# Two blocks on eight cores: one split buffer fewer and two load slots more for the own part's weights

### Which function is being tuned?

```python
def reference(...):
    x = first_block(x, c, positions, ...)      # adaptive norm, projections, retention and sparse attention, w_out
    return second_block(x, mem_2, ...)

def second_block(x, mem, ...):
    mem_n = rmsnorm_2(mem, g_mem)
    h = rmsnorm_2(x, g_mix)
    proj = h @ w_in
    (c_b, c_c, c_x, q, k, v, q_m, g1, g2, g3) = jnp.split(proj, cuts, axis=-1)
    y_conv = c_b * causal_dwconv3(c_c * c_x, conv_w, conv_b)
    y_moba = moba_attention(qh, kh, vh)
    y_mem = memory_cross_attention(q_m, mem_n, w_mem_kv, memq_gain, memk_gain)
    merged = (jax.nn.sigmoid(g1 + bg1) * (y_conv @ w_br_conv)
              + jax.nn.sigmoid(g2 + bg2) * (y_moba @ w_br_moba)
              + jax.nn.sigmoid(g3 + bg3) * (y_mem @ w_br_mem))
    x = x + merged @ w_o
    h2 = rmsnorm_2(x, g_ffn)
    a, b = jnp.split(h2 @ w_up, 2, axis=-1)
    a = causal_dwconv3(a, ffn_conv_w, ffn_conv_b)
    x = x + (jax.nn.silu(a) * b) @ w_down
    return x
```

### Which lines change?

Of the five double buffers (high and low) for split units in the own part the fifth, in `a_hi[:, 4:8]` and `a_lo[:, 4:8]`, is given up. It was used for units up to number 29 of the own part. Units are split three ahead in place of four (two ahead from unit 58 on, as before). The same memory becomes two more raw slots, 12 and 13, which join the ring at the start of the own part and may be loaded from the end of the memory's value projection on (`last_mem`). The ring of raw slots thus has 6, later 7, 8 and 10 slots where it had 4, 5, 6 and 8.

```diff
-LAST_FIFTH = 29
-
-SPLIT_AHEAD = 4
+SPLIT_AHEAD = 3
...
+LATE_SLOTS = [12, 13]
...
-    ring = [2, 3, 1 - pl.raw_slot[-1], pl.raw_slot[-1]]
+    ring = [2, 3, *LATE_SLOTS, 1 - pl.raw_slot[-1], pl.raw_slot[-1]]
...
     w = pl.w_slot[-1]
-    ring = [1 - w, 2, w, 3, 4]
+    ring = [1 - w, 2, w, 3]
...
-        if ring[0] == 4 and u - o > LAST_FIFTH:
-            ring = ring[1:]
         pl.w_slot.append(ring[0])
         ring = ring[1:] + ring[:1]
...
+        hi_at = nc.sbuf_base
         a_hi = sb("a_hi", [P, 16, S], F32R)
+        lo_at = nc.sbuf_base
         a_lo = sb("a_lo", [P, 16, S], F32R)
+
+        late = [nc.alloc_sbuf_tensor_at(f"late{i}", [P, 2048], F32, offset=at + 4 * S * 4)
+                for i, at in enumerate((hi_at, lo_at))]
...
+        raw_ring += [halves(v[:]) for v in late]
...
-        hi_ring = [w_hi[:, 0], w_hi[:, 1], a_hi[:, 8:12], a_hi[:, 12:16], a_hi[:, 4:8]]
-        lo_ring = [w_lo[:, 0], w_lo[:, 1], a_lo[:, 8:12], a_lo[:, 12:16], a_lo[:, 4:8]]
+        hi_ring = [w_hi[:, 0], w_hi[:, 1], a_hi[:, 8:12], a_hi[:, 12:16]]
+        lo_ring = [w_lo[:, 0], w_lo[:, 1], a_lo[:, 8:12], a_lo[:, 12:16]]
...
-        raw_in = [sem(f"raw_in{i}") for i in range(12)]
+        raw_in = [sem(f"raw_in{i}") for i in range(14)]
...
-                    if r > 8:
+                    if r in HIDDEN_SLOTS:
 
                         sp.wait_ge(ada_used, r)
+                    elif r in LATE_SLOTS and p is None:
+                        wait_beat(sp, last_mem)
```

### What did one profiled run look like?

How to read it: one execution, slowest core, us unless ns; L and a number is a source line. 1 busy time by engine, 2 the same in 40 slices (tenths; PEclk the granted TensorE clock), 3 DMA queues, 4 the chain that set the end, 5 groups by cost and what they waited for, 6 DMA issues and landing times.

```text
span 735.2 us, 9754 instructions; the slowest of 8 cores (722.2 to 735.2 us)
## 1 busy us (share of the span) xinstructions
PE 659.0 (90%) x3425; PEld 484.2 (66%) x3425; DVE 472.2 (64%) x946; ACT 361.7 (49%) x630; POOL 28.9 (4%) x22
## 2 busy tenths in 40 slices
PE   0488899898989899999999999899987999899987
PEld 0377887687878787877788887788644556453432
DVE  2687681357665557545766549755699779854472
ACT  2775320352355445543133858443858677463341
POOL 0000020041000000000000221000000000000000
PEclk9988888687899999999999999999999999999999
DMA  8995853111010101010115546546588759989994
GB/s 248 343 337 212 229 172 103 70 57 58 2 58 1 57 2 58 1 58 2 57 58 211 191 143 211 172 185 235 211 287 277 265 177 328 335 326 342 337 337 179
DMA packets 22862, 127.38 MB, mean 173 GB/s; under 512 B 2944, under 2 KB 3200, under 8 KB 11168
## 3 DMA queue, kind: packets, MB, share of 16 engines
q1 hardware_dynamic: 18992, 115.56, 45.8%
q10 hardware_dynamic: 3536, 10.94, 4.4%
q0 software_dynamic: 288, 0.28, 0.1%
HBM read 123.36 MB, written 2.36 MB: 171 GB/s over the span
## 4 chain that ended last, share of the span: by engine, by line
PE 63%; DVE 18%; ACT 8%; issue 6%; DMA 4%; ACTq 0%; DVEq 0%; SPq 0%
PE pj L1205 37%; PE po L1452 5%; DMA raw<-in_weights 4%; DVE w_lo L916 4%; DVE a_lo L916 3%; PE pt L1407 2%; PE sc L1188 2%; PE pj L1188 2%; ACT w_hi L1497 2%; PE pt L1356 1%; PE sc L1294 1%; PE sc L1272 1%; PE po L1151 1%; PE sc L1291 1%; DVE arena L1872 1%
## 5 line engine op out<-in xcount | busy, mean ns | idle before, releaser
L1205 PE MATMUL pj<-w_hi,a_hi 128*128 128x512 f32 (+2 forms) x492 | 207.0, 421 | 6.4 <-DVE a_lo L1884 5.0
L1205 PE MATMUL pj<-w_hi,a_lo 128*128 128x512 f32 (+2 forms) x492 | 196.9, 400 | 0.0
L1205 PE MATMUL pj<-w_lo,a_hi 128*128 128x512 f32 (+2 forms) x492 | 196.2, 399 | 0.0
L916 DVE TENSOR_TENSOR w_lo<-raw,w_hi 128x1024 fp32r<-128x1024 f32 x70 | 84.6, 1239 | 59.9 <-ACT w_hi L1497 58.6
L1205 PEld LDWEIGHTS pj<-w_hi,a_hi 128*128 128x128 f32 (+1 forms) x492 | 94.4, 192 | 30.2 <-issue 7.5
L1205 PEld LDWEIGHTS pj<-w_hi,a_lo 128*128 128x128 f32 (+1 forms) x492 | 93.9, 191 | 23.6
L1205 PEld LDWEIGHTS pj<-w_lo,a_hi 128*128 128x128 f32 (+1 forms) x492 | 94.5, 192 | 17.2
L1497 ACT ACTIVATE w_hi<-raw 128x1024 fp32r<-128x1024 f32 x70 | 71.5, 1054 | 49.3 <-DMA raw<-in_weights 27.3
L1452 PE MATMUL po<-arena 128*128 128x64 f32 (+2 forms) x400 | 51.0, 271 | 10.0 <-DVE arena L2137 6.2
L1452 PEld LDWEIGHTS po<-arena 128*128 128x128 f32 (+1 forms) x400 | 46.9, 185 | 15.0 <-DVE arena L2137 10.1
L2061 DVE TENSOR_REDUCE nmax<-sc 128x1 f32<-128x512 f32 (+5 forms) x76 | 36.1, 503 | 27.9 <-PE sc L1300 24.8
(11 more groups left out here) (266 smaller groups left out, 902.2 us busy)
## 6 DMA issues: line engine op xcount, KB each, us to landing
raw<-in_weights SPq DMA_DIRECT2D x49, 1024.0 KB, 6.4
arena<-in_weights SPq DMA_DIRECT2D x48, 1024.0 KB, 11.5
arena<-in_ada_t SPq DMA_DIRECT2D x12, 1024.0 KB, 20.6
arena<-in_x ACTq DMA_DIRECT2D x4, 512.0 KB, 13.2
arena<-in_x ACTq DMA_DIRECT2D x1, 2048.0 KB, 10.8
x_rows<-arena ACTq DMA_DIRECT2D x4, 512.0 KB, 3.6
arena<-in_mem ACTq DMA_DIRECT2D x1, 1024.0 KB, 9.4
arena<-in_b_gate ACTq DMA_DIRECT2D x6, 136.0 KB
```

What stands on the lines that cost most here:

```text
L916: return V.tensor_tensor(lo[:, z].rearrange("p k n -> p (k n)"), raw_ring[pl.raw_slot[u]][:, half], hi[:, z].rearrange("p k n -> p (k n)") ...
L1205: mm = pe.matmul(dst, st[x], mv[y], start=b["first"] and i == 0 and z == 0, stop=b["last"] and i == last and z == 2)
```

### How fast was the old version?

| | |
|---|---|
| median of 3 runs | 736.04 us (734.26 to 742.45) |
| the profiled execution | 737.07 us |
| its span, slowest core (core 5) | 735.2 us |
| spans of all cores | 722.2 to 735.2 us |
| TensorE busy, share of the span | 659.0 us, 90% |
| VectorE busy | 472.2 us, 64% |
| ScalarE busy | 361.7 us, 49% |
| DMA traffic | 127.38 MB, mean 173 GB/s |
| granted clock of core 5 | 0.948 |

### What was predicted before the run?

Transfers were taken as the limit from about 620 us on, VectorE in 540:560 and 620:640. The sum was 736.04 - 2.5 + 1 = 734.5 us, 8 in 10 between 728.5 and 740.5 us, within 1% at 0.81.

### Did it help?

Run time went down by 0.56%.

| | before | after |
|---|---|---|
| median of 18 runs each, side by side | 733.85 us | 729.89 us |
| ratio, 95% interval | | 0.9944 (0.9919 to 0.9969) |
| the profiled execution | 737.07 us | 728.06 us |
| its span, slowest core | 735.2 us (core 5) | 726.1 us (core 1) |
| granted clock of that core | 0.948 | 0.976 |

What follows compares the result with a forecast made beforehand.

Steps and rivals of the forecast that it cites:

- the two terms of the sum: Own part: 2.5 us gained at the end by earlier transfers, and 1 us lost by a smaller split reserve on VectorE.
- The transfers limit the end of the own part: Own part from about 620 us on: queues need about 3.1 us per unit, against TensorE 2.77 us and VectorE 2.36 us.
- the loads were never the wait before 690 us: Before 690 us no wait was for loads, so a large gain was not in sight.
- The transfers come about one unit, 3.1 us, sooner: Two slots more, each held one unit longer, leave one unit's lead before 620 us; end transfers come some 3 us sooner.
- Only what TensorE loses at the end can be had, 2.5 us: In 700:720 TensorE loses 3.15 us, 0.97 us of it before a late split; 2.5 us counted as gained.
- One unit of reserve less costs 1 us: VectorE-bound stretches 540:560 and 620:640: one split unit less puts up to 2.36 us back in the second; 1 us lost.
- the way to the other side: Rival: the reserve drains in both VectorE-bound stretches, costing 2 x 2.36 us; earlier transfers give back only 1 us; 739.8 us.

### Why was the prediction right in its direction and small in its size?

The forecast was 734.5 us from 736.04 us, 1.5 us gained, between 728.5 and 740.5 us and within 1%. The change gained 4.0 us by the medians of 18 runs (733.85 to 729.89 us, ratio 0.9944, 0.9919 to 0.9969), which lies in that range. The range is 12 us wide, eight times the gain that was forecast, so that it held says little; of the two terms of the sum one had the wrong sign and the other rested on a lead of the transfers that was less than half of the measured one.

The main cause is the two load slots. With the whole change but the slots the own part took 221.4 us, with them 216.5 us, where it was 220.1 us before; the kernel without them took 0.9994 (0.9947 to 1.0042) of the time before. With the slots added only from unit 28 on it took 1.0032 (1.0007 to 1.0058), an own part of 221.0 us; so they have to be there early. With the slots in the ring only up to unit 27 it was 218.3 us, half of the gain; so they have to stay. The part of the change that was not the slots, splitting three ahead, moved TensorE ahead too, but by itself gave nothing at the end: 221.0 us, ratio 1.0017 (0.9978 to 1.0056).

- **The transfers limit the end of the own part: right.** In the kernel before, ScalarE waited 4.13 and 1.21 us for units 54 and 55 to land, and a lead of TensorE of 1.0 us at unit 53, made by three ahead alone, was 0.3 us at unit 55 and a loss of 0.9 us at unit 59. With the slots no split waits for a transfer. That the loads were never the wait before 690 us is not quite so: in the kernel before, ScalarE waited 1.53 us for the landing of unit 11, 24.5 us into the own part of core 1, and 1.12 us for that of unit 49. A stretch with the queue full moved 342 GB/s; the Trainium skill, page "DMA: Bandwidth & Descriptors", section "Specifications", has about 358 GB/s as the limit of memory for one core, and by that rule the trace agrees over such stretches, with 342 GB/s at a share of 0.99; single slices of less than 4 us in the kernel before reach 415 GB/s, above it.
- **The transfers come about one unit, 3.1 us, sooner: mis-sized.** They came 7.4 us sooner (unit 59 landed at 188.0 us in place of 195.4). The prediction counted one unit of net lead at the pace of the queue, 3.1 us. But a lead is won where the loads wait for slots, and there a slot is worth the time in which the engines use up one unit. In units 15 to 18 TensorE needed 86.4 - 68.1 = 18.3 us for three units, 6.1 us each. The load of unit 24 was issued 62.6 us into the own part with the two slots and 74.8 us with everything but them, 12.2 us apart, which is twice 6.1 us; it landed 80.3 - 69.0 = 11.3 us sooner. Splitting three ahead in place of four, which holds each slot one unit longer, put it 3.3 us later. Put into the ring only from unit 28 on, where the queue is full, the same two slots brought unit 59 in only 0.2 us sooner than without them (197.3 against 197.5 us).
- **Only what TensorE loses at the end can be had, 2.5 us: about right.** From unit 53 to unit 59 TensorE's gain grew from 1.7 to 3.6 us, by 1.9 us, although the transfers had 7.4 us of lead: no split waits for them any more, and TensorE's own work is then the limit.
- **One unit of reserve less costs 1 us: wrong, in sign.** With three ahead in both, five split buffers and four gave TensorE the same times within 0.2 us up to unit 57. And for TensorE three ahead isn't a loss, nor is the larger loss seen that was named as the way to the other side, 2 x 2.36 us for a reserve that drains. Right behind the start of the own part VectorE is the limit, and one unit's split, 2.36 us, moves from before a step that TensorE waits for (a convolution) to behind it. TensorE's wait for it shrank from 1.86 to 0.20 us, and unit 9 ended 3.4 us sooner with only that constant changed. In the full change the wait is gone and unit 9 ended 3.8 us sooner; 2.1 us of this are given back up to unit 53, where 1.7 us are left. One place of this is seen: behind unit 9 TensorE's wait grew from 1.33 to 2.91 us on core 1. That the rest goes because the split has still to be done while VectorE stays the limit is argued, not shown. The prediction read a split that comes later as a smaller reserve, and didn't ask what VectorE does in its place.

So the gain of 3.6 us in the own part is 1.7 us of lead at unit 53 and 1.9 us behind it. The 1.7 us count only because the transfers no longer take them back: with three ahead and no slots the lead of 1.0 us ended as a loss of 0.9 us. That loss is not clear of noise, as the cores of one trace differ by up to 3.8 us in their own part (217.9 to 221.7 us). The opposite case, the slots with splitting four ahead, was not tried, since the slots lie in the memory of the fifth split buffer; how much of the 3.6 us the slots would bring without the new spacing is open.

### What carries over to other kernels?

In this kernel a load slot more was worth the time in which one unit is used up, not the time in which one is moved, and only in the stretch where the loads wait for a slot; add it before the queue is full and keep it, or the lead isn't there when the queue becomes the limit. On an engine with its work in order, preparing buffers further ahead puts that work in front of steps that others wait for: where that engine is the limit, a reserve can be too large. A gain of one engine has to be followed to the next limit, here the landing of the weights, before it is added to a sum.

### What did the runs show of the hardware?

A wait of 1.86 us on TensorE, in which 2.26 us passed from one start to the next (528.47 to 530.73 us, core 1 of the kernel before), came with a slow stretch behind it, on six of the eight cores. Before it the 128x512 matmuls of 68 rows began 0.23 us apart; after it, from 531.52 us on, they began 0.43 us apart for some 3 us, the granted clock at the lower of its two levels (1.2 and 2.4 GHz). The mean granted clock of 520:540 on that core was 0.91. With splits three ahead alone unit 9 ended 3.4 us sooner, where the wait itself was 1.86 us. The slow stretch wasn't saved for good: in the full change it stands at the end of the wait of 2.91 us that follows unit 9 and behind it, on all eight cores (starts 0.43 us apart from 540.40 us on, core 1). Nor does every such wait bring one: on the same core of the kernel before, the waits of 1.33 us (541.04 us) and of 2.74 us (546.99 us) were followed by the full clock, with a mean of 1.00 in 540:560. Which waits bring it is open. The Trainium skill, page "TensorE: Matmul & The Clock Gate", section "Wait — 56ns, not 53.3ns?", has 426.7 ns from start to start for 512 columns at the lower level and 215.7 ns at the full one; by that rule the trace agrees at the lower level (0.43 us) and lies a little above it at the full one (0.23 us).

A load that joins a full queue only waits longer: with two more load slots from unit 28 on, the median time from issue to landing rose from 14.2 to 23.0 us (loads into the arena, core 1), and unit 59 landed at the same time within 0.1 us (197.3 us against 197.2).
